# Product-key experts with bf16 pair one-hots and weights in 1 MB pieces

## What was changed

The gates' three parts, both keys of the tokens and the list of keys (copied by GpSimd) are now kept in bf16, the tokens' values twice side by side, so that all one-hots and gate products read bf16 pairs. The float32 keys and gates move into the routing scratch, and ScalarE waits for it from chunk 45 on instead of 50. The ring's three places become six halves; u and v are loaded two chunks at a time, and wider loads take two halves.

```diff
+HALF = PIECE // 2
-ROUTED = 50
+ROUTED = 45
...
+class Ring:
...
+    def take(self, cols, *key):
+        wide = cols > HALF
+        if wide and self.n % 2:
+            self.n += 1
+        i = self.n % len(self.tenant)
+        self.n += 1 + wide
+        before = [k for k in self.tenant[i:i + 1 + wide] if k]
+        self.tenant[i:i + 1 + wide] = [key] * (1 + wide)
+        self.place[key] = i
+        return i, [self.at["back", k] for k in before]
...
         def load(src, cols, *key):
-            buf, (s, n) = ring.take(*key)
-            i = ring.place[key]
+            i, before = ring.take(cols, *key)
             fills[i] += 1
-            S.wait_ge(s, n)
-            S.dma(buf[:, 0:cols], src, s_ring[i])
+            for s, n in before:
+                S.wait_ge(s, n)
+            S.dma(ring.half(i)[:, 0:cols], src, s_ring[i])
...
         def sp_u(l, c):
-            if c % 4 == 0:
-                load(d["peer_u"][l, c // 4], 4096, "u", l, c // 4)
+            if c % 2 == 0:
+                load(d["peer_u"][l, c // 4][:, c % 4 * 1024:c % 4 * 1024 + 2048], 2048, "u", l, c // 2)
 
         def sp_v(l, c):
-            if c % 4 == 0 and c < 128:
-                load(d["peer_v"][l, c // 4], 4096, "vt", l, c // 4)
+            if c % 2 == 0 and c < 128:
+                load(d["peer_v"][l, c // 4][:, c % 4 * 1024:c % 4 * 1024 + 2048], 2048, "vt", l, c // 2)
...
-            if c % 4 == 3:
-                ring.back(P, "u", l, c // 4)
+            if c % 2:
+                ring.back(P, "u", l, c // 2)
...
+        def pairs(a):
+            return a.rearrange("p t (b d) -> p t b d", d=2)
...
-            V.tt(Aoh[n % 2], bc(iota, 1, 16), bc(eg[:, 0, t0:t0 + 16], 2, 128), EQ, lag=FREE)
+            V.tt(pairs(Aoh[n % 2]), pairs(bc(keys16, 1, 16)), bc(e16[:, 0, t0:t0 + 16, :], 2, 64), EQ,
+                 lag=0 if n < 2 else FREE)
...
-            V.tt(eqb[n % 2], bc(iota[:, q * 32:q * 32 + 32], 1, 16), bc(eg[:, 1, t0:t0 + 16], 2, 32), EQ, lag=FREE)
+            V.tt(pairs(eqb[n % 2]), pairs(bc(keys16[:, 32 * q:32 * q + 32], 1, 16)), bc(e16[:, 1, t0:t0 + 16, :], 2, 16), EQ,
+                 lag=FREE)
...
-                V.tt(Boh[n % 2][:, k, :, :], eqb[n % 2], bc(gs[:, k, t0:t0 + 16], 2, 32), MUL, lag=k)
+                V.tt(pairs(Boh[n % 2][:, k, :, :]), pairs(eqb[n % 2]), bc(gsb[:, k, t0:t0 + 16, :], 2, 16), MUL, lag=k)
...
-            if c % 4 == 3:
-                ring.back(V, "vt", l, c // 4)
+            if c % 2:
+                ring.back(V, "vt", l, c // 2)
...
-            V.cp(gsb[:, 0, :], eg[:, 2, :])
-            V.cp(gs[:, 0, :], gsb[:, 0, :])
+            V.cp(gsb[:, 0, :, :], bc(eg[:, 2, :], 2, 2))
+            V.cp(e16, bc(eg[:, 0:2, :], 3, 2), lag=1)
+            V.cp(gs[:, 0, :], gsb[:, 0, :, 0], lag=1)
...
         def pool_peer(l):
             after_stage(G, "mix", l)
+            G.cp(keys16, iota)
+            G.mark("keys listed", l)
             end_stage(G, "G", "peer", l)
```

More of the change, by code:

```diff
@@ L230, in back, with __init__, restart, half @@
         self.at.put(("back", key), q.sem, q.n)
+class Ring:
+    def __init__(self, places, at):
+        self.places, self.at, self.place = list(places), at, {}
+        self.restart()
+    def restart(self):
+        self.n, self.tenant = 0, [None] * (2 * len(self.places))
+    def take(self, cols, *key):
[8 more added lines that the diff above has]
+        return i, [self.at["back", k] for k in before]
+    def half(self, i):
+        return self.places[i // 2][:, i % 2 * HALF:]
+    def of(self, *key):
+        return self.half(self.place.get(key, 0))
+    def back(self, q, *key):
+        self.at.put(("back", key), q.sem, q.n)
 def bc(ap, axis, n):
@@ L291, in par @@
             return pp[:, c:c + n]
-        ring = Slots([ring_t[:, i * PIECE:(i + 1) * PIECE] for i in range(NSLOT)], at)
-        s_ring = [sem(f"ring{i}_landed") for i in range(NSLOT)]
-        fills = [0] * NSLOT
+        ring = Ring([ring_t[:, i * PIECE:(i + 1) * PIECE] for i in range(NSLOT)], at)
+        s_ring = [sem(f"ring{i}_landed") for i in range(2 * NSLOT)]
+        fills = [0] * (2 * NSLOT)
         banks = Slots(bank, at)
@@ L449, in pe_mod @@
             P.wait_ge(*at["silu c"])
-            w = ring.of("w_mod", j).rearrange("p (c n) -> p c n", c=8)
+            w = ring.of("w_mod", j)[:, 0:PIECE].rearrange("p (c n) -> p c n", c=8)
             for dc in range(8):
@@ L559, in pe_project_out @@
             P.wait_ge(*at["landed", ("w_out", l, k)])
-            w = ring.of("w_out", l, k).rearrange("p (c n) -> p c n", c=4)
+            w = ring.of("w_out", l, k)[:, 0:PIECE].rearrange("p (c n) -> p c n", c=4)
             for tk in range(2):
@@ L576, in pe_mixing @@
                 P.wait_ge(*at["landed", ("w_inA", l, j)])
-                w = ring.of("w_inA", l, j).rearrange("p (c n) -> p c n", c=8)
+                w = ring.of("w_inA", l, j)[:, 0:PIECE].rearrange("p (c n) -> p c n", c=8)
                 for half in range(2):
@@ L905, in build @@
         top[0] = 0
-        eg = ar4(3, 2, 128).rearrange("p k t n -> p k (t n)")
-        gs = ar4(3, 1, 256).rearrange("p k o n -> p k (o n)")
-        gsb = ar(384).bitcast(BF16).rearrange("p (k n) -> p k n", k=3)
+        gsb = ar(768).bitcast(BF16).rearrange("p (k n d) -> p k n d", k=3, d=2)
+        e16 = ar(512).bitcast(BF16).rearrange("p (c n d) -> p c n d", c=2, d=2)
+        keys16 = ar(64).bitcast(BF16)
         H0 = top[0]
@@ L916, in build @@
         eqb = [ar(256).bitcast(BF16).rearrange("p (t b) -> p t b", t=16) for _ in range(2)]
-        top[0] = ARENA - 11200
+        top[0] = ARENA - 12736
         assert H0 + 256 * ROUTED <= top[0]
+        eg = ar4(3, 2, 128).rearrange("p k t n -> p k (t n)")
+        gs = ar4(3, 1, 256).rearrange("p k o n -> p k (o n)")
         pq = [ar3(4, 256) for _ in range(2)]
@@ L979, in pe_stage1 @@
         def pe_stage1(l, c):
-            P.wait_ge(*at["landed", ("u", l, c // 4)])
+            P.wait_ge(*at["landed", ("u", l, c // 2)])
             if c >= 2:
                 P.wait_ge(*at["gelu", l, c - 2])
-            w = ring.of("u", l, c // 4).rearrange("p (i c a) -> p i c a", i=4, c=8)
-            P.mm(bU[c % 2][:, 0:256], [(w[:, c % 4, dc, :], xT[:, dc, :]) for dc in range(8)])
+            w = ring.of("u", l, c // 2)[:, 0:HALF].rearrange("p (i c a) -> p i c a", i=2, c=8)
+            P.mm(bU[c % 2][:, 0:256], [(w[:, c % 2, dc, :], xT[:, dc, :]) for dc in range(8)])
             P.mark("up", l, c)
-            if c % 4 == 3:
-                ring.back(P, "u", l, c // 4)
+            if c % 2:
+                ring.back(P, "u", l, c // 2)
         def pe_build(l, n):
@@ L1014, in pe_peer @@
                 P.wait_ge(*at["landed", ("wq", l, j)])
-                w = ring.of("wq", l, j).rearrange("p (c n) -> p c n", c=8)
+                w = ring.of("wq", l, j)[:, 0:PIECE].rearrange("p (c n) -> p c n", c=8)
                 for hf in range(2):
@@ L1137, in dve_split_v @@
         def dve_split_v(l, c):
-            w = ring.of("vt", l, c // 4).rearrange("p (i n) -> p i n", i=4)[:, c % 4, :]
+            w = ring.of("vt", l, c // 2)[:, c % 2 * 1024:c % 2 * 1024 + 1024]
             V.wait_ge(*at["v high", l, c])
@@ L1162, in dve_peer @@
             V.mark("experts", l)
-            V.cp(gsb[:, 0, :], eg[:, 2, :])
-            V.cp(gs[:, 0, :], gsb[:, 0, :])
+            V.cp(gsb[:, 0, :, :], bc(eg[:, 2, :], 2, 2))
+            V.cp(e16, bc(eg[:, 0:2, :], 3, 2), lag=1)
+            V.cp(gs[:, 0, :], gsb[:, 0, :, 0], lag=1)
             V.tt(eg[:, 2, :], eg[:, 2, :], gs[:, 0, :], SUB)
-            V.cp(gsb[:, 1, :], eg[:, 2, :])
-            V.cp(gs[:, 1, :], gsb[:, 1, :])
-            V.tt(gs[:, 2, :], eg[:, 2, :], gs[:, 1, :], SUB)
+            V.cp(gsb[:, 1, :, :], bc(eg[:, 2, :], 2, 2))
+            V.cp(gs[:, 1, :], gsb[:, 1, :, 0])
+            V.tt(gsb[:, 2, :, :], bc(eg[:, 2, :], 2, 2), bc(gs[:, 1, :], 2, 2), SUB)
             V.mark("gates split", l)
+            V.wait_ge(*at["keys listed", l])
             for n in range(16):
@@ L1220, in act_split_v @@
         def act_split_v(l, c):
-            A.wait_ge(*at["landed", ("vt", l, c // 4)])
+            A.wait_ge(*at["landed", ("vt", l, c // 2)])
             if c >= 3:
                 A.wait_ge(*at["down", l, c - 3])
-            A.act(v_hi[c % 3], ring.of("vt", l, c // 4).rearrange("p (i n) -> p i n", i=4)[:, c % 4, :], ACT.Copy)
+            A.act(v_hi[c % 3], ring.of("vt", l, c // 2)[:, c % 2 * 1024:c % 2 * 1024 + 1024], ACT.Copy)
             A.mark("v high", l, c)
@@ L1361, in pe_task @@
             P.wait_ge(*at["landed", ("w_hg", kind, k)])
-            w = ring.of("w_hg", kind, k).rearrange("p (c n) -> p c n", c=8)
+            w = ring.of("w_hg", kind, k)[:, 0:PIECE].rearrange("p (c n) -> p c n", c=8)
             cs = slice(ct * 128, ct * 128 + 128)
@@ L1495, in pe_mixer @@
             P.wait_ge(*at["ckv"])
-            w = ring.of("w_kvb").rearrange("p (v c n) -> p v c n", v=2, c=2)
```

(14 more changed lines are left out.)

## What the kernel has to compute

```python
def _peer(x, wq, subkeys, u_tab, v_tab):
    ...
    s = jnp.einsum('thcd,ckd->thck', q, subkeys).astype(jnp.float32)
    sv, si = lax.top_k(s, PEER_TOPK)
    cand = (sv[:, :, 0, :, None] + sv[:, :, 1, None, :]).reshape(T, PEER_HEADS, PEER_TOPK * PEER_TOPK)
    cv, ci = lax.top_k(cand, PEER_TOPK)
    ea = jnp.take_along_axis(si[:, :, 0], ci // PEER_TOPK, axis=-1)
    eb = jnp.take_along_axis(si[:, :, 1], ci % PEER_TOPK, axis=-1)
    experts = (ea * PEER_KEYS + eb).reshape(T, PEER_HEADS * PEER_TOPK)
    gate = jax.nn.softmax(cv, axis=-1).reshape(T, PEER_HEADS * PEER_TOPK).astype(x.dtype)
    ...
        act = jax.nn.gelu(jnp.einsum('cd,ced->ce', xc, u_tab[ec]))
        return jnp.einsum('ce,ced->cd', act * gc, v_tab[ec])
```

## The kernel as it stood

| what | before |
| --- | --- |
| median of three runs | 4375.6 us |
| the profiled execution, its span | 4377.61 us, 4375.8 us |
| PE, DVE, ACT busy | 3942.4, 2018.1, 895.2 us |
| first product-key layer, loop of 128 steps | about 505 to 1260 us of the span |
| second product-key layer, 1620 to 2406 us: PE waits for DVE, for u weights | 34.8, 17.4 us |
| DMA, mean over the span | 193 GB/s |

### Its profile

How to read it: one execution, slowest core, us unless ns; L and a number is a source line. 1 busy time by engine, 2 the same in 40 slices (tenths; PEclk the granted TensorE clock), 3 DMA queues, 4 the chain that set the end, 5 groups by cost and what they waited for, 6 DMA issues and landing times.

```text
span 4375.8 us, 54878 instructions
## 1 busy us (share of the span) xinstructions
PE 3942.4 (90%) x23468; PEld 2746.5 (63%) x23468; DVE 2018.1 (46%) x3441; ACT 895.2 (20%) x1502; POOL 154.4 (4%) x135
## 2 busy tenths in 40 slices
PE   6989999998988899999998979998869999999986
PEld 5778878886777688887876756565643333332333
DVE  4276645748754497255758533355532111111112
ACT  2311111223434111212233421223300000000000
POOL 0000000000000000000000000021200000000000
PEclk9799999999998899999999989999979999999998
DMA  4433323443344333333443331211129999999993
GB/s 182 155 135 138 132 116 131 159 155 135 135 165 155 134 137 125 124 136 135 154 154 123 137 127 49 106 58 58 58 81 413 427 428 427 428 427 428 425 398 145
DMA packets 62282, 846.18 MB, mean 193 GB/s; under 512 B 6800, under 2 KB 8976, under 8 KB 10160
## 3 DMA queue, kind: packets, MB, share of 16 engines
q1 hardware_dynamic: 62032, 842.60, 47.9%
HBM read 841.52 MB, written 1.05 MB: 193 GB/s over the span
## 4 chain that ended last, share of the span: by engine, by line
PE 67%; DVE 15%; DMA 13%; ACT 3%; issue 2%; SPq 0%; POOL 0%; DVEq 0%; ACTq 0%
PE bank L83 65%; DVE arena L119 6%; DMA ring<-in_w_gu_dram 6%; DMA ring<-in_peer_u_dram 3%; DMA arena<-in_w_gu_dram 3%; ACT arena L109 2%; DVE vlo L119 2%; PE bank L96 2%; DVE arena L187 1%; DVE arena L181 1%; DVE arena L193 1%; DVE arena L145 1%; DVE arena L133 1%; DVE arena L125 1%; DVE arena L127 1%
## 5 line engine op out<-in xcount | busy, mean ns | idle before, releaser
L83 PE MATMUL bank<-xT,ring 128*128 128x256 f32 x5120 | 1174.1, 389 | 55.7 <-DMA ring<-in_peer_u_dram 33.4
L83 PEld LDWEIGHTS bank<-xT,ring 128*128 128x128 f32 x5120 | 988.2, 195 | 197.8 <-DMA ring<-in_peer_u_dram 35.9
L83 PE MATMUL bank<-arena 128*128 128x32 bf16 (+7 forms) x9660 | 926.6, 291 | 145.7 <-DVE arena L119 108.5
L83 PEld LDWEIGHTS bank<-arena 128*128 128x128 bf16 (+4 forms) x9660 | 544.4, 126 | 522.9 <-issue 294.5
L83 PE MATMUL bank<-ring,arena 128*64 128x512 f32 (+1 forms) x2304 | 592.5, 606 | 39.5 <-DMA ring<-in_w_gu_dram 33.7
L109 ACT ACTIVATE arena<-bank 128x256 f32<-128x256 f32 (+2 forms) x484 | 223.8, 462 | 1975.2 <-PE bank L83 1484.6
L83 PEld LDWEIGHTS bank<-ring,arena 128*64 128x64 f32 (+1 forms) x2304 | 194.4, 146 | 427.3 <-issue 328.5
L119 DVE TENSOR_TENSOR arena<-arena 128x512 bf16<-128x512 bf16 (+6 forms) x636 | 424.4, 703 | 82.0 <-ACT arena L109 67.9
L119 DVE TENSOR_TENSOR vlo<-ring,vhi 128x1024 fp32r<-128x1024 f32 x256 | 313.2, 1224 | 267.2 <-PE bank L83 249.8
L83 PE MATMUL bank<-vhi,phi 128*128 128x512 f32 x1024 | 432.3, 422 | 0.0
L83 PE MATMUL bank<-vhi,plo 128*128 128x512 f32 x1024 | 406.7, 397 | 0.0
(11 more groups left out here) (105 smaller groups left out, 1665.9 us busy)
## 6 DMA issues: line engine op xcount, KB each, us to landing
ring<-in_w_gu_dram SPq DMA_DIRECT2D x85, 2048.0 KB, 19.3
ring<-in_peer_u_dram SPq DMA_DIRECT2D x64, 2048.0 KB, 8.7
ring<-in_peer_v_dram SPq DMA_DIRECT2D x64, 2048.0 KB, 8.6
arena<-in_w_gu_dram SPq DMA_DIRECT2D x55, 2048.0 KB, 19.4
ring<-in_w_dn_dram SPq DMA_DIRECT2D x41, 2048.0 KB, 17.9
arena<-in_w_dn_dram SPq DMA_DIRECT2D x29, 2048.0 KB, 20.6
ring<-in_w_hg_dram SPq DMA_DIRECT2D x14, 2048.0 KB, 8.6
ring<-in_w_mod_dram SPq DMA_DIRECT2D x12, 2048.0 KB, 7.8
```

The costliest lines, as they stand in the source:

```text
L83: i = self.e.matmul(o, l, r, start=start, stop=stop)
```

## A guess before measuring

The prediction took TensorE as nearly always the limit, kept waiting by weight stops and VectorE. Terms of 24, 28, 4 and about 3 us gave 59 us per layer, 118 us for two: 4258 us, range 4225 to 4325.

## Measured

Run time went down by 3.3%.

With the change the kernel takes 4226.18 us (median of four runs, 4222.7 to 4228.56) against 4374.68 us before: a ratio of 0.9665, 95% interval 0.9648 to 0.9681, 148.5 us less.

A forecast was written before the change was run, and what follows sets the result against it.

The forecast's parts named there:

- The stops for weights would go: First product-key layer: with 1 MB pieces in six half places, TensorE's six stops for the first expert table, 16.0 us, vanish.
- The stops were worth 24 us per layer: Stretch holding the weight stops: 16.0 us of waits plus 8 us from full clock instead of 0.97, together 24 us.
- the middle of the bounds: VectorE's builds: bf16 forms bounded by 5.03 us and 0.8 us per build; the middle, 2.9 us, was taken.
- Steps 52 to 92 would then be TensorE's, 28 us less per layer: Later twelve-step stretches: TensorE becomes the limit, 51.64 us falls to 42 us, 9.6 us less in each of three.
- The first builds would give 4 us: The wait at the last of the first sixteen builds was expected to give 4 us.
- the stretch between 3 us: The stretch between the first builds and the later twelve-step stretches was expected to give about 3 us.
- The strongest way to slower: VectorE's four-level patterns take half again as long, 7.5 us per build; kernel about 4480 us; chance of slower 0.04.
- The other case named: Pair patterns gain nothing on VectorE; only the 48 us of the weight stops remain, 4327 us.

## Looking back

### Why the prediction was right, and two of its terms too small

The change makes the kernel 148.5 us faster (4374.68 to 4226.18 us) for two causes that act mainly in different stretches of both product-key layers, and each was shown by itself. The forecast was a gain of 59 us per layer, so 4258 us; the two layers gained 71.6 and 69.5 us. The time lies 1.2 us above the lower end of the range given, 4225 to 4325 us: with two terms too small, that it still fell inside is partly luck.

The larger: VectorE set the pace of steps 52 to 92, where each of the forty steps needs a weight split and sixteen of them a build of gates (one-hots and gate products for TensorE). There TensorE waited 28.0 us for VectorE before and 3.6 us after. Reading each token's key and gate as two bf16 copies side by side cut a build on VectorE from 5.03 to 2.90 us. With this part alone, on the ring of three 2 MB places, the kernel took 78.7 us less (4284.64 beside 4363.38 us), and these steps took 136 us in place of 172. The smaller: in steps 0 to 28 TensorE stopped for the first table, because its transfer stood in one queue behind a transfer of the second table that waited for its place, and then ran beside it. With the half places alone the kernel took 64.8 us less (4298.59 us), and these steps 283 us in place of 314. The two savings make 143.5 us.

**The stops for weights would go.** Right. That the order made them was argued from the trace; the run that kept 2 MB pieces and only issued each transfer of the second table one step later shows it: 4301.68 us beside 4363.38 us, and no wait for the first table left. Here smaller pieces are one way to free places sooner, and the reordering reaches the same without them. How much of a stop is the wait in the queue, and how much the two transfers under way together, no run separates. Behind the waiting transfer the first table's landed about 13 us after its issue, in the reordered run in a median of 8.6 us; those 4.4 us are longer than each of four of the five stops concerned, and make most of the fifth, 5.15 us. So by an estimate from these rows the late issue used up the slack, and most of the stop itself came from the transfers running at once.

**The stops were worth 24 us per layer.** Too small: 31.5 us in the first layer, 32.5 in the second. The step summed the waits that the profile puts down to the first table, 16.0 us, and 8 us of clock. The whole stretch held 18.75 us without TensorE work (314.03 less 295.28), because a last stop, for the second table, reached TensorE by way of VectorE and stood under its name. And the lower clock cost 12.7 us: the same 2130 records were busy 295.28 us before and 282.56 us after. The timeline of TensorE before shows two chunks of stage 1 (32 records) ahead of a stop, and the two right behind it:

```profile
662.38 7.15 PE L83 MATMUL bank<-xT,ring 128*128 128x256 f32 x32
...
676.00 10.21 PE L83 MATMUL bank<-xT,ring 128*128 128x256 f32 x32 [2.51 <-DMA ring<-in_peer_u_dram]
```

An idle time of 2.51 us was followed by 3.1 us more for the same work. That is the largest: behind the other stops for the first table of 2.4 to 5.2 us the 32 records took 8.6 to 8.9 us, and behind that of 0.5 us 7.2 us, no more than usual.

**A bf16 build costs VectorE 2.9 us, the middle of the bounds.** Right: 2.90 us. By rows of before the middle was only a choice between 0.8 and 5.03 us, so as far as they go the close hit is luck. The forms of 2048 and 512 elements take 1219 and 420 ns, that is 0.52 ns per element, half of 1.04, above the same 0.15 us. When the same bf16 values were read once and repeated, the forms took 2285 and 687 ns again: the pair gives the rate, the type alone nothing. The Trainium skill, page "Vector Engine (DVE) Microarchitecture Reference", section "Performance modes — why throughput varies by op and dtype", has two sources of 2-byte operands run at two results per cycle where a row is read again and again, and at one where a single element is; both runs agree, 1219 ns with the pair and 2285 ns without.

**Steps 52 to 92 would then be TensorE's, 28 us less per layer.** The mechanism is right, the size was 36.5 us in the first layer and 33.5 in the second. Twelve steps took 41.2 us where 42 was forecast (51.8 before), and the stretch has forty steps, where the sum counted three times twelve, at 9.6 us each (28.8 us, put down as 28). TensorE's granted clock there rose from 0.92 to 1.00, so its busy time fell by 12.1 us beside the 24.3 us of gaps.

**The first builds would give 4 us, the stretch between 3 us.** The first gave 3.6 us. The second gave nothing: between steps 28 and 52 TensorE was busy for all of the 164.60 us on both sides. The few idle us that the forecast put there lay ahead of step 28 and behind step 52; round windows had cut across the stretches.

**The strongest way to slower**, pair patterns that take half again as long, did not come: the four-level patterns take about half of the time (1219 against 2285 ns). The other case named, pairs that gain nothing, would have left only the stops, given as 48 us; the half places alone gave 64.8 us.

### What to carry to other kernels

In a queue that issues in program order, a transfer that waits for its place holds the next one, which may be the urgent one, and here the two then ran at once: before making pieces smaller, look at what the queue was waiting for, and move the issue of the patient transfer behind the urgent one; here that was one number. When VectorE must repeat a 16-bit value along a row, store it twice and let the innermost axis read the pair: that nearly halved the time (1219 against 2285 ns for 2048 elements), where the 16-bit type alone gave nothing. A cheaper engine pays only where it set the pace: 33 us less work of VectorE was worth 36.5 us in one stretch, and 23 us less was worth nothing in the one ahead of it.

### What the runs showed of the hardware

More than a third of a layer's gain was clock. In steps 0 to 28 TensorE's gaps went from 18.75 us to none, in steps 52 to 92 from 28.0 to 3.6 us, and both stretches then ran at a granted clock of 1.00, 2.4 GHz, where before the mean was 0.96 and 0.92. The same records of TensorE took 24.8 us less (12.7 + 12.1) of the 68 us gained there in the first layer. Right behind the gap of 5.15 us, from 579.76 to 583.00 us, the granted clock was 0.50, which is 1.2 GHz. In steps 0 to 28 seven gaps of 0.5 to 5.2 us so cost about two thirds again of their length in the work behind them (12.7 us beside 18.75 us). In steps 52 to 92 sixteen waits of at most 2.2 us went with a mean clock of 0.92, and sixteen of at most 0.2 us, after the change, with 1.00.

The time of a stretch paced by VectorE varies by itself: with float32 one-hots, or bf16 ones without pairs, steps 52 to 92 took from 167.5 to 173.3 us, at mean clocks from 0.96 to 0.92. Both ends came up in the two layers of one execution, that with bf16 one-hots without pairs (167.52 and 173.28 us). So the gain of that stretch, 36.5 and 33.5 us here, is known to some 5 us.
